# Latent attention scores as a 64-row and a 32-row matmul, and a new order in the last projection tile

**Profile.** One profiled execution on the slowest core, in us unless ns is written; L12 is line 12 of the kernel. 1 busy time (PEld: TensorE's weight loads), 2 busy tenths in 40 slices (PEclk: granted clock), 3 DMA queues, 4 the chain that ended last, 5 costly groups with the idle time before them and its releaser, 6 DMA issues.

```text
span 2200.8 us, 35090 instructions
## 1 busy us (share of the span) xinstructions
PE 2001.4 (91%) x12392; PEld 1063.3 (48%) x12392; DVE 1102.1 (50%) x2291; ACT 543.5 (25%) x1010; POOL 226.2 (10%) x311
## 2 busy tenths in 40 slices
PE   5999988999999779999699999799999996999992
PEld 3555545666666533333155555456666663333330
DVE  3545556666666442323135554666666664323224
ACT  0212123343444211111111111334444441111110
POOL 0000001111111111111000000011111111112110
PEclk9999999999999989999899999899999997999996
DMA  6011031311121479999721210332111116999986
GB/s 246 39 38 56 21 134 49 116 58 57 65 68 48 178 293 403 383 405 393 290 98 73 91 62 19 125 125 76 58 57 57 57 56 261 361 396 396 390 342 265
DMA packets 90488, 368.97 MB, mean 168 GB/s; under 512 B 14208, under 2 KB 15488, under 8 KB 71936
## 3 DMA queue, kind: packets, MB, share of 16 engines
q1 hardware_dynamic: 71936, 312.47, 37.2%
q0 software_dynamic: 13824, 33.58, 3.9%
q10 hardware_dynamic: 4608, 21.37, 2.4%
HBM read 321.23 MB, written 62.91 MB: 175 GB/s over the span
## 4 chain that ended last, share of the span: by engine, by line
PE 70%; issue 11%; DMA 8%; DVE 8%; ACT 1%; POOL 1%; SPq 0%; DVEq 0%; POOLq 0%; ACTq 0%
PE PS L712 17%; PE PS L1006 11%; PE PS L904 9%; DMA work<-h_dram,work 6%; PE PS L1022 6%; PE PS L832 5%; PE PS L854 3%; PE PS L722 3%; PE PS L835 3%; PE PS L867 2%; PE PB L845 2%; PE PA L845 1%; DVE work L1512 1%; DMA qreg<-y_dram 1%; PE PA L995 1%
## 5 line engine op out<-in xcount | busy, mean ns | idle before, releaser
L1006 PE MATMUL PS<-wreg,work 128*32 128x512 f32 x1920 | 284.5, 596 | 0.0
L1307 DVE COPY work<-PB 128x512 f32<-128x512 f32 (+1 forms) x232 | 157.2, 678 | 245.5 <-PE PB L769 103.1
L712 PE MATMUL PS<-wreg 128*128 128x512 f32 (+2 forms) x640 | 237.9, 525 | 1.8 <-ACT wreg L1098 1.8
L904 PE MATMUL PS<-wreg,work 128*128 128x512 f32 x512 | 227.5, 598 | 0.7
L1006 PE MATMUL PS<-qreg,work 128*32 128x512 f32 x1152 | 227.7, 597 | 0.0
L1512 DVE CUSTOM_DVE_ANT_0 work<-PS,wreg 128x1024 f32<-128x1024 f32 x128 | 152.5, 1220 | 94.5 <-PE PS L832 94.3
L1167 ACT ACTIVATE work<-work,mn 128x1024 f32<-128x1024 f32 x128 | 146.8, 1148 | 183.7 <-DVE mn L1512 181.8
L712 PE MATMUL PS<-wreg,work 128*128 128x512 f32 (+2 forms) x480 | 178.3, 524 | 0.0
L712 PEld LDWEIGHTS PS<-wreg 128*128 128x128 f32 x640 | 118.6, 190 | 102.7 <-issue 88.0
L1006 PEld LDWEIGHTS PS<-wreg,work 128*32 128x32 f32 x1920 | 75.4, 110 | 174.1 <-issue 169.4
L1735 DVE TENSOR_TENSOR work<-work,PS 128x256 f32<-128x256 f32 x48 | 20.2, 421 | 269.9 <-ACT work L1241 269.9
(11 more groups left out here) (213 smaller groups left out, 2777.9 us busy)
## 6 DMA issues: line engine op xcount, KB each, us to landing
wreg<-in_w_gate SPq DMA_DIRECT2D x40, 1024.0 KB, 7.8
wreg<-in_w_up SPq DMA_DIRECT2D x40, 1024.0 KB, 11.4
wreg<-in_w_down SPq DMA_DIRECT2D x40, 1024.0 KB, 12.8
qreg<-in_w_gate SPq DMA_DIRECT2D x24, 1024.0 KB, 6.5
qreg<-in_w_up SPq DMA_DIRECT2D x24, 1024.0 KB, 9.0
qreg<-in_w_down SPq DMA_DIRECT2D x24, 1024.0 KB, 13.3
out<-work SPq DMA_DIRECT2D x32, 512.0 KB, 2.7
wreg<-in_alibi SPq DMA_DIRECT2D x16, 1024.0 KB, 5.5
```

Of the source, the lines that this page charges most:

```text
L712: t = pe.matmul(PS[:, c * HALF:c * HALF + w], hT1[odd][:, k, :], win[:, k, c0:c0 + w], start=(k == 0), stop=(k == KD - 1))
L904: t = pe.matmul(OUT[half], catT[:, k, :], wo[:, k, half * HALF:(half + 1) * HALF], start=(k == 0), stop=(k == 5))
L1006: m = pe.matmul(GU[rows, :].rearrange("p (m n) -> p m n", m=2), gT[r][:, k, rows], gate_up_of(home(expert_in(t, b), g))[:, :, k, :], start ...
L1307: t = dve.tensor_copy(dst, src)
```

**Old kernel.**

| what | us |
|---|---|
| median of 3 runs | 2204.28 |
| lowest and highest | 2200.91, 2205.54 |
| profiled execution, its own time | 2202.58 |
| its span in the trace | 2200.8 |
| TensorE matmuls busy | 2001.4 (91%) |
| VectorE busy | 1102.1 (50%) |
| ScalarE busy | 543.5 (25%) |
| GpSimd busy | 226.2 (10%) |
| mean granted clock | 0.965 |

**Reference program.**

```python
for l in range(DEPTH):                                  # DEPTH = 2, SEQ = D_MODEL = 1024, all float32
    h = _rms_norm(x, norm1_g[l])
    proj = h @ w_in[l]                                  # 1024 x 2144
    dq, dk, dv, cq, ckv, kr, pu = jnp.split(proj, IN_SPLITS, axis=-1)
    dq = _rms_norm(dq.reshape(b, s, 4, 2, 64), ...)     # differential heads: 4 heads, 2 maps each
    dk = _rms_norm(dk.reshape(b, s, 4, 2, 64), ...)
    o_diff = _diff_attention(...)                       # softmax(s1) - lam * softmax(s2), ALiBi bias
    q = (_rms_norm(cq, ...) @ mla_w_uq[l]).reshape(b, s, 4, 64 + 32)
    kv = (_rms_norm(ckv, ...) @ mla_w_ukv[l]).reshape(b, s, 4, 64 + 64)
    q_nope = _rms_norm(q[..., :64], mla_q_nope_norm_g[l])
    q_rope = _rotate(_rms_norm(q[..., 64:], ...), cos, sin)
    k_nope = _rms_norm(kv[..., :64], mla_k_nope_norm_g[l])
    k_rope = _rotate(_rms_norm(kr, ...), cos, sin)      # one rotary key, shared by the 4 heads
    # _mla_attention:
    sc = (jnp.einsum('bqhd,bkhd->bhqk', qn, k_nope) + jnp.einsum('bqhr,bkr->bhqk', qr, k_rope)) * scale
    p = jax.nn.softmax(sc, axis=-1)
    o_mla = jnp.einsum('bhqk,bkhe->bqhe', p, v)
    o_pool = _multi_scale_pool(pu, pool_w[l], pool_scale[l])
    x = x + jnp.concatenate([o_diff, o_mla, o_pool], axis=-1) @ w_out[l]
    x = x + _hier_moe(_rms_norm(x, norm2_g[l]), ...)    # 4 groups x 8 experts, top 2 of one group
```

**Modification.** A latent head's score was one matmul over 96 rows (64 latent, 32 rotary) for each half of the keys. Now two heads share a layout: the 64-row parts of two heads lie on the two halves of the partitions (`knT`), and the one rotary key lies there four times (`krT`), so that two heads times two halves of the keys are four matmuls on 32 rows each. Both heads of a pair are computed together (`scores_mla`), at u = 2 and u = 4, where one head was computed at each of u = 2 to 5. The rotary query is written twice per head, the latent keys take three transposes in place of four, and ScalarE and VectorE evacuate queries and keys in two operations each in place of one. The waiting for `od_kept` and the routing product of the previous tile go ahead of `turn_probs(6)`. In the last tile of phase 1 `up_kv` goes ahead of the keys' projection, and the values' projection is cut in two with `turn_mla` between the halves. A small load of the gains is split in three.

```diff
@@ -397,7 +397,9 @@
 
         L = Lay(qreg)
         kT = L.take(DH, SEQ)
-        kmT = L.take(MH, SEQ)
+        knT = L.take(MH // 2, SEQ)
+        krT = L.take(SEQ)
+        L.at += SEQ
         V = L.take(NT, DH * DV)
         VM = L.take(NT, MH * MV)
         win = flat(wreg, 0, (KD, D_IN))
...
@@ -410,11 +412,14 @@
         L.at = 7 * D
         sq = L.take(O_PU)
         mj = L.take(MH * MQ + MH * P)
-        qc, kc = L.take(MH, MQ), L.take(MH, MQ)
+        qc, kc = L.take(MH * P), L.take(3 * P)
         latT = L.take(3, P)
-        rt, rt2 = L.take(MH, ROPE), L.take(MH, ROPE)
+        rt, rt2 = (flat(qreg, 7 * SEQ + i * MH * ROPE, (MH, ROPE)) for i in range(2))
         qout = L.take(2 * HALF)
         wuq, wukv = L.take(2, MH * MQ), L.take(MH * P)
+        qcn, kcn = (a[:, 0:MH * NOPE].rearrange("p (h d) -> p h d", h=MH) for a in (qc, kc))
+        qcr = qc[:, MH * NOPE:MH * P].rearrange("p (h a r) -> p h a r", h=MH, a=2)
+        kcr = kc[:, MH * NOPE:3 * P].rearrange("p (g r) -> p g r", g=4)
         rope = L.take(4 * NT, ROPE).rearrange("p (a t) r -> p a t r", a=4)
 
         wo = flat(wreg, 6400, (KD, D))
...
@@ -522,7 +528,7 @@
 
         def maps(u, only=None):
 
-            both = (2 * u, 2 * u + 1) if u < DH else (u + 4,)
+            both = (2 * u, 2 * u + 1) if u < DH else (u + 4, u + 5) if u % 2 == 0 else ()
             return both if only is None else both[only:only + 1]
 
         tok = lambda i: bass.ds(i * P, P)
...
@@ -705,13 +718,15 @@
                         t = pe.transpose(bank[:, k * P:(k + 1) * P], xn1[:, (k0 + k) * P:(k0 + k + 1) * P], ident)
                     t.then_inc(full, 1)
 
-            def project(c, odd):
+            def project(c, odd, rows=range(KD)):
                 c0, w = CHUNKS[c]
-                pe.wait_ge(s.proj_kept, kept.next())
-                for k in range(KD):
+                if rows[0] == 0:
+                    pe.wait_ge(s.proj_kept, kept.next())
+                for k in rows:
                     t = pe.matmul(PS[:, c * HALF:c * HALF + w], hT1[odd][:, k, :], win[:, k, c0:c0 + w],
                                   start=(k == 0), stop=(k == KD - 1))
-                t.then_inc(s.proj_full, 1)
+                if rows[-1] == KD - 1:
+                    t.then_inc(s.proj_full, 1)
 
             def project_first():
                 win_c.next()
...
@@ -770,10 +785,10 @@
 
             def turn_mla():
                 pe.wait_ge(s.mla_normed, mln.next())
-                for c, bank, full, src in ((ta, PA, s.ta_full, qc), (tb, PB, s.tb_full, kc)):
+                for c, bank, full, src, parts in ((ta, PA, s.ta_full, qc, 4), (tb, PB, s.tb_full, kc, 3)):
                     pe.wait_ge(c.sem, c.next())
-                    for h in range(MH):
-                        t = pe.transpose(bank[0:MQ, h * P:(h + 1) * P], src[:, h, :], ident)
+                    for j in range(parts):
+                        t = pe.transpose(bank[:, j * P:(j + 1) * P], src[:, j * P:(j + 1) * P], ident)
                     t.then_inc(full, 1)
 
             def phase1():
...
@@ -793,12 +808,18 @@
                     turn_rest(first)
                     project(3, odd)
                     up_q()
-                    project(1, odd)
-                    up_kv()
-                    if not last:
+                    if last:
+                        up_kv()
+                        project(1, odd)
+                        project(2, odd, range(KD // 2))
+                        turn_mla()
+                        project(2, odd, range(KD // 2, KD))
+                    else:
+                        project(1, odd)
+                        up_kv()
                         turn_x()
-                    project(2, odd)
-                    turn_mla()
+                        project(2, odd)
+                        turn_mla()
                 pe.wait_ge(s.band_ready, 1)
                 body(1, False, True)
                 body(0, False)
...
@@ -827,13 +848,27 @@
                     free_scores(m + nxt, expd.k, biased.k)
                     for half in range(2):
                         ks = slice(half * HALF, (half + 1) * HALF)
-                        if u < DH:
-                            r = slice(64 * (m % 2), 64 * (m % 2) + 64)
-                            t = pe.matmul(S[m % 2][:, ks], q[r, u * P:(u + 1) * P], kT[r, u, ks],
-                                          start=True, stop=True)
-                        else:
-                            t = pe.matmul(S[m % 2][:, ks], q[0:MQ, u * P:(u + 1) * P], kmT[0:MQ, u - DH, ks],
-                                          start=True, stop=True)
+                        r = slice(64 * (m % 2), 64 * (m % 2) + 64)
+                        t = pe.matmul(S[m % 2][:, ks], q[r, u * P:(u + 1) * P], kT[r, u, ks],
+                                      start=True, stop=True)
+                    t.then_inc(s.scores_ready, 1)
+
+            def scores_mla(q, pair):
+
+                free_scores(2 * pair + 9, expd.k, biased.k)
+                at = HALF + pair * P
+                for half in range(2):
+                    ks = slice(half * HALF, (half + 1) * HALF)
+                    for h in range(2):
+                        r = slice(NOPE * h, NOPE * h + NOPE)
+                        pe.matmul(S[h][:, ks], q[r, at:at + P], knT[r, pair, ks], start=True, stop=False)
+                at += 2 * P
+                for h in range(2):
+                    for half in range(2):
+                        ks = slice(half * HALF, (half + 1) * HALF)
+                        r = slice((2 * h + half) * ROPE, (2 * h + half + 1) * ROPE)
+                        t = pe.matmul(S[h][:, ks], q[r, at:at + P], krT[r, ks], start=False, stop=True,
+                                      tile_position=((2 * h + half) * ROPE, 0))
                     t.then_inc(s.scores_ready, 1)
 
             def turn_probs(u):
...
@@ -909,6 +944,10 @@
                 def body(i, odd, first, last):
                     q, q_next = qs[odd], qs[1 - odd]
                     for u in range(8):
+                        if u == 6:
+                            pe.wait_ge(s.od_kept, odk.next())
+                            if not first:
+                                route_tile()
                         turn_probs(u)
                         if u == 2 and first:
                             evacuated(ta)
...
@@ -917,14 +956,12 @@
                             values_diff(2, True, 1)
                             evacuated(ta)
                             evacuated(tb)
-                        if u <= 5:
+                        if u < 2:
                             scores(q, u + 2)
+                        if u in (2, 4):
+                            scores_mla(q, u // 2 - 1)
                         if u == 1 and not first:
                             turn_updated(1)
-                        if u == 6:
-                            pe.wait_ge(s.od_kept, odk.next())
-                            if not first:
-                                route_tile()
                         if u == 7:
                             if not last:
                                 pe.wait_ge(s.q_loaded, ql.next())
...
@@ -1122,7 +1159,8 @@
 
             def keep_mla(i):
                 act.wait_ge(s.ta_full, ta.next())
-                scaled(qout[0:MQ, HALF:2 * HALF], PA[0:MQ, :], der[0:MQ, MQS:MQS + 1]).then_inc(s.ta_free, 1)
+                scaled(qout[:, HALF:HALF + 2 * P], PA[:, 0:2 * P], der[:, MQS:MQS + 1])
+                scaled(qout[:, HALF + 2 * P:2 * HALF], PA[:, 2 * P:4 * P], MQ ** -0.5).then_inc(s.ta_free, 1)
                 act.wait_ge(s.ta_free, mine.next() + 1)
                 act.dma_start(q_dram[i], qout).then_inc(s.q_stored, 16)
                 qst.next()
...
@@ -1145,13 +1183,20 @@
                         square_x()
 
                     keep_latents()
-                    keep_projected(i, ORDER[1:4])
-                    if not last:
+                    if last:
+                        keep_projected(i, ORDER[1:3])
+                        roots(12)
+                        keep_projected(i, ORDER[3:4])
+                        keep_mla(i - 1)
+                        roots(NSTAT)
+                        keep_projected(i, ORDER[4:])
+                    else:
+                        keep_projected(i, ORDER[1:4])
                         keep_x(1 - odd)
-                    roots(12)
-                    keep_projected(i, ORDER[4:])
-                    keep_mla(i - 1)
-                    roots(NSTAT)
+                        roots(12)
+                        keep_projected(i, ORDER[4:])
+                        keep_mla(i - 1)
+                        roots(NSTAT)
                 with n.loop(act, "p1", 0, NT // 2 - 1) as j:
                     body(j * 2 + 1, 1, False)
                     body(j * 2 + 2, 0, False)
...
@@ -1416,7 +1461,7 @@
                 do(dve.tensor_tensor(rt2[:, 0, 0:16], kr[:, 16:32], rope[:, 3, i, 0:16], ALU.mult))
```

(39 more changed lines are left out.)

**Estimate beforehand.** Both attention loops were taken as bound by TensorE, busy 285.7 of 290 us at full clock. 2204 + 69 us added in the tiles - 17 us given back = 2256 us, range 2222 to 2280.

**After the run.** The edit cost 6.1% of the run time.

The changed kernel took 2336.91 us (median of 4 runs, 2334.02 to 2343.24) against 2204.87 us: a ratio of 1.0607, 95% interval 1.0579 to 1.0635. It is 132 us slower, where 52 us slower was forecast. The profiled execution has a span of 2337.8 us against 2200.8 us, and its mean granted clock is 0.934 against 0.965. The kernel before took 2206.71 us beside the first four experiments and 2204.9 us beside the last two; ratios are taken to these, and differences of times between experiments are good to about 2 us.

The account below looks back on a forecast made before the run.

Parts of the forecast that it names:

- Waits of 1.7 us and then a latent product 2.9 us late: Middle tile: TensorE waits 1.7 us after the u=2 pair; latent values start at 578.45 against 575.57 after the u=4 pair.
- A pair of maps takes 2.7 us instead of 3.44: Latent score matmuls on TensorE: 1.9 us for the 64-row part and 0.8 for the 32-row part, against 3.44 before.
- The upside of 2163 us: Strongest opposite case: evacuations keep up, the full matmul saving and the phase 1 gain stand; chance of faster 0.12.
- the 17 us given back: Expected gains: 15 us at the end of phase 1 and 2 us from one transpose less per tile.
- the 0.86 us and 27 us that stand beside it: Full matmul saving stated in the opposite case: 0.86 us for 32 pairs, 27 us.
- The moved routing product costs 1.6 us per tile: Routing product ahead of the transposes no longer fills the wait for the last mixed map: about 1.6 us more.
- 4.5 us per tile: Added time in each of 14 tiles: latent values 2.9 us later plus 1.6 us for the moved routing product.
- 2.9 us more in the first tiles: Added time in the two first tiles; with 4.5 us in 14 tiles, 69 us together.
- 15 us come back at the end of phase 1: Latent keys' product a 7 us projection earlier: 5 us of TensorE's norms wait and 2.5 us of clock per layer.
- The 2 us for one transpose less per tile: Saving expected from one transpose less in each tile, 2 us for the kernel.

Follow-up runs that it names:

- the first four experiments: Kernel before with maps paired, 2253.85 us; kernel after with one map per VectorE/ScalarE step, 2302.06; with wait filled by matmuls, 2289.47; with routing product put back, 2274.4.
- the last two: Kernel after with one map per VectorE/ScalarE step and routing product put back, 2241.7 us; kernel before with only the new last projection tile order, 2198.73 us.

**Why the direction was right and the size wrong.**

**The main cause.** The kernel became 132 us slower because both latent maps of a pair now reach VectorE and ScalarE in one step, and later than a single map did, so that TensorE waits for them; these waits, together with the routing product right behind the longest of them, let its clock fall to half. Both engines work in order: two maxima (2.35 us together) and two exponentials (1.1 us each) stand ahead of the copies of the transposes that TensorE needs. It waits 1.38 us before one product with the values and 3.21 us before the next; before the change it waited 0.51 us at the second place and not at the first.

Three kernels divide the loss among them, each with one step more than the one ahead of it. Pairing the maps alone, on the old 96-row matmuls, took 2253.85 us, 47 us more than the kernel before (ratio 1.0215). With the split matmuls, their layout and the new last projection tile added, and the routing product where it was, the kernel took 2274.4 us, 21 us more. With the routing product moved ahead of the transposes, which is the full change, it took 2336.91 us, 62 us more. The pairing costs without any split, but the split in this form costs too: its four 32-row pieces finish both maps together, the first maximum starts 3.09 us after the pair instead of 1.91, and TensorE's wait before the latent values is 3.21 us instead of 2.23. The split was not run alone. The new last projection tile by itself gains 6 us, so the split's share of this step is an estimate of 27 us; and the 62 us of the routing product were measured behind the longer wait that the split makes.

Two more kernels bear on the clock and the waits; what they won overlaps with the steps above and is not to be added. Filling the 3.21 us wait of the full change with matmuls whose product is not used took 47 us away. One map per step on VectorE and ScalarE, with the routing product put back, took 95 us away.

**"Waits of 1.7 us and then a latent product 2.9 us late": right in kind, somewhat small.** The trace has 1.38 us, and the latent values start 3.5 us later in the tile (45.8 us after the previous tile's pooling matmul instead of 42.25).

**"A pair of maps takes 2.7 us instead of 3.44": too good.** The 64-row part took 1.92 us from start to start and the 32-row part 1.07 us, 2.99 us together: 0.45 us saved per pair instead of 0.74. (The upside of 2163 us follows from 0.74 us for each of 32 pairs, 24 us, and the 17 us given back; the 0.86 us and 27 us that stand beside it do not give it.) Four 32-row pieces, eight passes of 0.43 us one after the other, went in 1.07 us, 3.2 times as fast. The Trainium skill, "TensorE: Matmul & The Clock Gate", section "Measured speedup vs the span model", has 3.07 times for four row tiles of 32; the trace agrees. "TensorEngine Tiling (Array Packing)", section "PSUM Bottleneck", of the Trainium skill warns that tiling speeds up TensorE but not the emptying of PSUM. Here, too, the engines that take the scores out set the pace of the step; with the 96-row matmuls left as they were they already made TensorE wait 1.23 and 2.23 us.

**"The moved routing product costs 1.6 us per tile": right for the wait, and only a part of its price.** With the long wait filled, a tile without any loss of clock takes 57.2 us, 5.0 us more than before; 3.5 us of it is the late latent product and 1.5 us this. But the product put back took 62 us off 14 tiles, over 4 us each: the clock then fell behind the 3.21 us wait in 10 of 16 tiles instead of 15, and was back sooner.

**The step that failed: the clock was left out of the cost.** The sum took all waits in the tiles at full clock, 4.5 us per tile, and at full clock it would have been nearly right (5.0 us). The tiles took 58.8 and 64.0 us in turn, on average 9 us more than before. Behind the 3.21 us wait the granted clock was 0.50, the 1.2 GHz of its two levels: the values took 3.68 us instead of 1.97, and the routing product 3.63 instead of 1.87. Over the 14 steps from tile to tile, 128 us more in all less 70 us for the 5.0 us leaves an estimate of 58 us for the clock. Filling the wait gave 47 us of it back.

**"2.9 us more in the first tiles": far too little.** The first tile, from the first scores to the pooling matmul, took 66.9 us instead of 57.1. It has the 3.2 us wait twice (before the last differential values and before the latent values), each with slow matmuls behind it.

**"15 us come back at the end of phase 1": mis-sized.** The wait for the norms fell from 6.4 to 1.4 us per layer, the 5 us that were forecast. The clock did not come back in the first layer's first scores, which took 3.79 us against 3.76. With the new order of the last projection tile alone the kernel gained 6 us (ratio 0.9974, interval 0.9962 to 0.9985): VectorE then waits 4.7 us for the bias table, whose load is issued only behind the last projection. The 2 us for one transpose less per tile were not measured by themselves.

**What stays open.** With one map per step and the routing product back, the kernel is still 37 us slower than before. TensorE's waits for ScalarE before the values add up to 50 us there instead of 15, and in 8 of 16 tiles the clock falls, for 1.6 us each. Why it falls in one tile and not in the next, behind the same wait, no run settles. Nor was a split tried that finishes the first map, 64-row and 32-row part, before it begins the second; whether it would keep the 0.45 us and give the first map over sooner is not known.

**What to carry to other kernels.**

When two results are handed over together instead of one by one, follow the in-order queues of the engines that take them: whatever stood between the two results now stands behind both. Look also at when the first of the two is ready: shorter matmuls that finish both at the end can hand the first one over later than longer ones did. A wait of TensorE has two prices, its own length and the clock of the work behind it, so look in the trace at the duration of the same instruction before and behind the wait, and in every tile, since the clock can fall in some and not in others. Small matmuls right behind a wait are a poor place for that: a group of transposes between the values and the routing product was worth 62 us here, of which the routing product's own wait explains 21.

**What the runs showed of the hardware.**

In how many of the 16 tiles the first latent values ran slower than at the full clock (1.97 us), by the wait ahead of them and the work behind them:

| kernel | wait, us | behind the values | slow in |
|---|---|---|---|
| before | 0.51 | transposes | 0 of 16 |
| full change, wait filled with matmuls | 0.53 | routing product | 0 of 16 |
| one map per step, routing product put back | 2.08 | transposes | 8 of 16 |
| one map per step alone | 2.08 | routing product | 12 of 16 |
| pairing alone, 96-row matmuls | 2.23 | transposes | 3 of 16 |
| routing product put back alone | 3.21 | transposes | 10 of 16 |
| full change | 3.21 | routing product | 15 of 16 |

In the first tile of each layer there is no routing product, and transposes follow in every kernel.

- The length of the wait alone did not decide whether the clock fell: behind 2.23 us it fell in fewer tiles than behind 2.08 us, and behind 3.21 us it stayed up in some.
- How long it stayed low went with the work that followed. With transposes behind the values it was back by the end of the routing product at the latest, which took at most 2.12 us, against 1.87. With the routing product at once (16 passes of 36 columns) it was low in some tiles for some 15 us, through the product (3.63 us), another wait of 0.87 us and the next scores (3.79 us instead of 1.99).
- The full change alternates from tile to tile, 58.8 and 64.0 us, with the same wait of 3.21 us in both: in the shorter tiles the values are slow (3.5 us) and the routing product is not (1.98 us).
